# Turning the carried residual chunks with VectorE's 32x32 block transposes instead of TensorE

## The edit

For the residual chunks that are carried inside a stage (chunks 0 to 2 of the attention's output projection, of the first down projection and of the gMLP's output projection, nine in all) TensorE's eight transposes go. VectorE turns them instead, with 16 block transposes a chunk, two behind each of pieces 1 to 4 and four behind pieces 0 and 5 of the next chunk. What ScalarE does with the turned chunk moves from behind piece 1 to behind piece 6, and VectorE's gained low part from behind piece 1 to behind piece 7. The last chunk of each of these stages is turned by TensorE as before.

```diff
--- before.py
+++ after.py
@@ -467,7 +467,7 @@
                 with act.Fori(1, ND) as c:
                     for p in range(PD):
                         ahead(base, c, PD, p)
-                        if p == 1:
+                        if p == 6:
                             norm_chunk(m, c - 1)
 
             residual_rest(1, AT_SBO)
@@ -509,9 +509,9 @@
                     ahead(AT_DOWN[0], it, 2 * PF, t)
                     if t == PD and it == 0:
                         hidden_high(0, NF - 1)
-                    if t == 1 and it > 0:
+                    if t == 6 and it > 0:
                         norm_chunk(2, 2 * it - 1)
-                    if t == PF + 1:
+                    if t == PF + 6:
                         norm_chunk(2, 2 * it)
 
 
@@ -621,6 +621,19 @@
                         out=tile(xT_lo, k), in0=tp[half(k // TC)][:, (k % TC) * S:(k % TC + 1) * S],
                         scalar=cols[:, k:k + 1], in1=tile(xT_hi, k).bitcast(f32), op0=ALU.mult, op1=ALU.subtract)
                 last.then_inc(n_lo[0], 1)
+
+            def turn_residual(which, m, p, seen):
+                units = ((0, 1), (2,), (3,), (4,), (5,), (6, 7))[p] if p < 6 else ()
+                if p == 0:
+                    dve.wait_ge(res_ready[which], seen)
+                for n in units:
+                    for b in (2 * (n % 2), 2 * (n % 2) + 1):
+                        a = n // 2
+                        last = nc.vector.transpose(
+                            tp[0][b * Q:(b + 1) * Q, :].rearrange("p (k r q t) -> p k r q t", k=TC, r=RT, q=4)[:, :, :, a],
+                            res[a * Q:(a + 1) * Q, :, :].rearrange("p r (k q c) -> p k r q c", k=TC, q=4)[:, :, :, b])
+                if p == 5:
+                    last.then_inc(n_turned[m], 1)
 
             def mean_square(m, seen):
 
@@ -743,7 +756,8 @@
                 with dve.Fori(1, ND) as c:
                     for p in range(PD):
                         ahead(base, c, PD, p)
-                        if p == 1:
+                        turn_residual(which, m, p, c)
+                        if p == 7:
                             gained_low(m, c - 1, c)
                         if p == PD - 1:
                             dve.wait_ge(n_sq[m], c)
@@ -808,7 +822,9 @@
                         turn_hidden(0, NF - 1, t)
                     if it == 0 and t == PD + 1:
                         hidden_low(0, NF - 1)
-                    if t % PF == 1 and c:
+                    if c:
+                        turn_residual(1, 2, t % PF, c)
+                    if t % PF == 7 and c:
                         gained_low(2, c - 1, c)
                     if t % PF == PF - 1:
                         if c:
@@ -1116,17 +1132,14 @@
                     if p == 1 + i:
                         scores(g, i)
 
-            def residual_rest(which, m, base, hi, lo):
+            def residual_rest(which, base, hi, lo):
                 with pe.Fori(1, ND) as c:
                     for p in range(PD):
                         piece(base, c, PD, p, c, p * KP, KD, hi, lo)
-                        if p == 1:
-
-                            pe.wait_ge(res_ready[which], c)
-                            turn(tp[0], res).then_inc(n_turned[m], 1)
+                    pe.wait_ge(res_ready[which], c)
 
             pe.wait_ge(v_out, ND)
-            residual_rest(0, 1, AT_SBO, hid_hi, hid_lo)
+            residual_rest(0, AT_SBO, hid_hi, hid_lo)
 
 
             def ffn_up(layer, which):
@@ -1163,7 +1176,6 @@
                     if t % PF == 1 and t + it > 1:
 
                         pe.wait_ge(res_ready[1], it * 2 + t // PF)
-                        turn(tp[0], res).then_inc(n_turned[2], 1)
 
 
             for p in range(PD):
@@ -1221,7 +1233,7 @@
                     pe.wait_ge(y_ready, ND)
                     turn(tp[0], res).then_inc(y_turned, 1)
             pe.wait_ge(gelu_ready, 2 * ND)
-            residual_rest(2, 3, AT_GMO, hid_hi, hid_lo)
+            residual_rest(2, AT_GMO, hid_hi, hid_lo)
             ffn_up(1, 2)
             for it in range(ND // 2):
                 for t in range(2 * PF - 2):
```

## The program it belongs to

```python
def swiglu_ffn(h, w_gate_up, w_down):
    gate, up = jnp.split(h @ w_gate_up, 2, axis=-1)
    return (jax.nn.silu(gate) * up) @ w_down

h = x
for i in range(DEPTH):          # DEPTH = 2
    if i == 0:
        h = h + stick_breaking_mixer(rmsnorm(h, sb_norm[j]), sb_w_qkv[j], sb_w_o[j])
    else:
        h = h + chunked_gmlp_mixer(rmsnorm(h, gm_norm[j]), gm_w_in[j], ..., gm_w_o[j])
    h = h + swiglu_ffn(rmsnorm(h, ffn_norm[i]), ffn_w_gate_up[i], ffn_w_down[i])
return rmsnorm(h, final_norm)
```

## Where the time went without the edit

| what | value |
|---|---|
| median of 3 runs | 2131.3 us (2130.96 to 2132.09) |
| the profiled execution: its own time, its span | 2131.03 us, 2129.3 us |
| TensorE matmul busy | 2114.7 us, 99% of the span |
| VectorE busy, ScalarE busy | 1273.8 us (60%), 971.2 us (46%) |
| chain of waits | TensorE 99% |
| ScalarE high part of a piece | x751, mean 1061 ns |
| VectorE low part of a piece | x751, mean 1224 ns |
| VectorE 32x32 block transpose, 32x256 | x352, mean 456 ns |
| TensorE transpose of a 128x128 block of `res` | x128 (16 chunks of 8), median 272 ns |
| granted clock, 0 to 5 us, 5 to 9, 9 to 12, 12 to 16 | 1.00, 0.87, 0.60, 1.00 |
| TensorE busy in these windows | 3.47, 1.50, 3.00, 4.00 us |

### Its profile

How to read it: one execution, slowest core, us unless ns; L and a number is a source line. 1 busy time by engine, 2 the same in 40 slices (tenths; PEclk the granted TensorE clock), 3 DMA queues, 4 the chain that set the end, 5 groups by cost and what they waited for, 6 DMA issues and landing times.

```text
span 2129.3 us, 27482 instructions
## 1 busy us (share of the span) xinstructions
PE 2114.7 (99%) x9577; PEld 1754.8 (82%) x9577; DVE 1273.8 (60%) x1454; ACT 971.2 (46%) x1106; POOL 16.0 (1%) x29
## 2 busy tenths in 40 slices
PE   9999999999999999999999999999999999999998
PEld 7888888888888888888888888888888888888886
DVE  5556566566766666654444565556766666664444
ACT  6545555544444444444445444554444444444443
POOL 1000000000000000000000000000000000000000
PEclk9999999999999999999999999999999999999999
DMA  7555544666666666555556665566666666665554
GB/s 260 184 161 176 168 157 158 197 193 193 195 190 189 197 193 193 192 183 202 189 191 204 188 198 175 184 188 193 194 190 192 194 193 193 192 198 190 196 192 144
DMA packets 207129, 402.46 MB, mean 189 GB/s; under 512 B 12304, under 2 KB 12896, under 8 KB 206688
## 3 DMA queue, kind: packets, MB, share of 16 engines
q1 hardware_dynamic: 206352, 398.51, 60.0%
q0 software_dynamic: 688, 3.18, 0.4%
q10 hardware_dynamic: 32, 0.01, 0.0%
HBM read 399.55 MB, written 2.10 MB: 189 GB/s over the span
## 4 chain that ended last, share of the span: by engine, by line
PE 99%; DMA 0%; DVE 0%; issue 0%; ACT 0%; SPq 0%; POOLq 0%; POOL 0%; DVEq 0%; ACTq 0%
PE acc L972 32%; PE acc L974 32%; PE acc L973 32%; PE tp L982 1%; PE tp L1206 0%; DMA h<-in_x 0%; PE tp L1038 0%; PE tp L1028 0%; PE tp L1051 0%; PE tp L1029 0%; PE tp L1030 0%; PE tp L1052 0%; PE tp L1050 0%; PE acc L1249 0%; PE acc L1247 0%
## 5 line engine op out<-in xcount | busy, mean ns | idle before, releaser
L601 DVE TENSOR_TENSOR w_lo<-raw,w_hi 128x1024 fp32r<-128x1024 f32 x751 | 915.4, 1224 | 666.7 <-ACT w_hi L325 664.9
L325 ACT ACTIVATE w_hi<-raw 128x1024 fp32r<-128x1024 f32 x751 | 793.1, 1061 | 930.7 <-PE acc L974 926.1
L972 PE MATMUL acc<-w_hi,xT 128*128 128x512 f32 x2048 | 800.9, 391 | 0.0
L974 PE MATMUL acc<-w_hi,xT 128*128 128x512 f32 x2048 | 797.7, 389 | 0.0
L973 PE MATMUL acc<-w_lo,xT 128*128 128x512 f32 x2048 | 797.5, 389 | 0.0
L974 PEld LDWEIGHTS acc<-w_hi,xT 128*128 128x128 f32 x2048 | 384.7, 188 | 80.5
L972 PEld LDWEIGHTS acc<-w_hi,xT 128*128 128x128 f32 x2048 | 385.0, 188 | 78.4
L973 PEld LDWEIGHTS acc<-w_lo,xT 128*128 128x128 f32 x2048 | 384.9, 188 | 78.3
L972 PE MATMUL acc<-w_hi,hid_hi 128*128 128x512 f32 x944 | 368.5, 390 | 0.9 <-DVE hid_lo L676 0.9
L974 PE MATMUL acc<-w_hi,hid_lo 128*128 128x512 f32 x944 | 367.4, 389 | 0.0
L973 PE MATMUL acc<-w_lo,hid_hi 128*128 128x512 f32 x944 | 367.3, 389 | 0.0
(11 more groups left out here) (123 smaller groups left out, 481.4 us busy)
## 6 DMA issues: line engine op xcount, KB each, us to landing
raw<-in_ffn_w_gate_up SPq DMA_DIRECT2D x352, 512.0 KB, 4.5
raw<-in_ffn_w_down SPq DMA_DIRECT2D x176, 512.0 KB, 3.7
raw<-in_sb_w_qkv SPq DMA_DIRECT2D x95, 512.0 KB, 4.3
raw<-in_gm_w_in SPq DMA_DIRECT2D x64, 512.0 KB, 4.4
raw<-in_sb_w_o SPq DMA_DIRECT2D x32, 512.0 KB, 4.1
raw<-in_gm_w_o SPq DMA_DIRECT2D x32, 512.0 KB, 4.2
h<-in_x SPq DMA_DIRECT2D x3, 512.0 KB, 9.2
gain_bc<-in_gm_v_norm POOLq DMA_DIRECT2D x1, 1024.0 KB, 8.7
```

What stands on the lines that cost most here:

```text
L325: nc.scalar.activation(w_hi[:, p % RING], raw[:, p % RING], ACT.Copy).then_inc(hi_ready, 1)
L601: nc.vector.tensor_tensor(w_lo[:, p % RING], raw[:, p % RING], w_hi[:, p % RING].bitcast(f32), ALU.subtract).then_inc(lo_ready, 1)
L972: nc.tensor.matmul(dst, hi[:, kt, rs], w_hi[:, p % RING, k], start=(kt == 0), stop=False)
L974: last = nc.tensor.matmul(dst, lo[:, kt, rs], w_hi[:, p % RING, k], start=False, stop=(kt == K - 1))
```

## A guess before measuring

TensorE, busy 99% of the span, was taken to bound the kernel. The terms -7.9 + 14.4 + 3 = +9.5 us gave 2140.8 us, range 2134 to 2147 us.

## On the chip

The edit cost 0.58% of the run time.

| what | before | after |
|---|---|---|
| median | 2131.32 us (2130.96 to 2132.09, 4 runs) | 2143.99 us (2143.24 to 2144.35, 4 runs) |
| ratio to before | | 1.0058, 95% interval 1.0046 to 1.007 |
| profiled execution: its own time, its span | 2131.03, 2129.3 us | 2144.35, 2142.6 us |
| TensorE share of the chain of waits | 99% | 93% |
| TensorE transposes of `res` | 128 | 56 |

A forecast was written before the change was run, and what follows sets the result against it.

The forecast's parts named there:

- nine chunk transposes at 0.88 us each give 7.9 us: Nine of the sixteen chunk transposes leave TensorE; each costs 0.88 us there, so 7.9 us are gained.
- 22 pieces absorb the lag: Down projection: a piece lasts 2.72 us, low part takes 1.2, two block transposes 0.9; over 22 pieces lag is made up.
- late chain of norm work, high part, low part and gained low part: Both output projections: first chunk's gained low part ends at 25.8 us against 21.8 us; lag 5.7, then about 7 us.
- TensorE stands still for 7.2 us at each of two heads: Head of both up projections: TensorE waits about 7.2 us each for the third chunk's low part, 14.4 us.
- If the pause brings the half clock again: Behind the pause at both up projections' heads: matmuls lose some 1.5 us more at each place, 3 us.

## Review

### Why the prediction was right

The kernel became 12.7 us slower (2131.32 to 2143.99 us). **The main cause:** at the head of both up projections (before their first matmul) TensorE stands still for 7.4 us, 14.8 us in all, until VectorE has the low part of the third carried chunk times its gain (the gained low part). It then runs for some microseconds at half clock, 4.4 us; the nine transposes that it no longer does give back 7.9 us. VectorE is late because in its list the gained low part stands behind the low part of a weight piece, which waits 3.69 us for ScalarE. Moving only the gained low part ahead of it, with every instruction kept, gave 2124.86 us: 19.1 us less, which is all of the loss and 6.4 of the 7.9 us of gain.

- *TensorE bounds the kernel, and nine chunk transposes at 0.88 us each give 7.9 us.* It held. With one statement moved the kernel took 6.4 us less than before, and two pauses of 0.7 us are left in it: 7.9 - 1.4 = 6.5. With the down projection alone changed (three of the nine) it took 2129.47 us, 1.8 us less, with an interval that ends at no change; in its trace the down projection itself is 2.7 us shorter, 0.9 us a chunk.
- *The block transposes fit beside the low parts in the middle pieces, and 22 pieces absorb the lag.* It held in the down projection, which became 2.7 us shorter without a new wait, and the block transposes took 456 ns as before. In the output projections it missed in part: with the lag that VectorE has in the third carried chunk, two low parts of weight pieces came late in each, four waits and about 1.1 us. The sum had nothing for them.
- *In chunks of 8 pieces the late chain of norm work, high part, low part and gained low part ends 4 us after the chunk, then later with each chunk: 5.7 us, 7 us.* It held within 0.3 us: after the first carried chunk the gained low part ended 3.9 us behind the chunk's end, after the second 5.9, after the third 7.3. The two parts were told apart by a kernel that put only ScalarE's norm work behind piece 6 and VectorE's gained low part behind piece 7, and left the transposes to TensorE: 2142.86 us, with a pause of 3.3 us at each head. So place and order make 3.3 us of each pause, and what is left, 4.1 us, came with moving the transposes to VectorE, which lags by them.
- *TensorE stands still for 7.2 us at each of two heads, 14.4 us.* It held: 7.24 and 7.25 us of idle time were measured, 14.8 us by the starts of the matmuls.
- *If the pause brings the half clock again, 1.5 us more at each place, 3 us.* The mechanism held and the size was too small: 2.3 and 2.1 us, 4.4 in all. The prediction took it from the windows of granted clock at the kernel's start (0.87 and 0.60). Filling the pause with 28 useless matmuls, which leaves its length as it is, kept the clock at 1.00 and took 4.7 us off.

The sum was 9.5 us and is 12.4 us from the trace: 0.4 us more from the pauses, 1.4 from the clock, 1.1 from the small waits. All three misses go the same way, so none hid another. Direction, main cause and place were right, and the term mis-sized most was the clock behind a pause.

For the clock, the Trainium skill's page "TensorE: Matmul & The Clock Gate", section "Why this matters for your kernels", advises against longer idle gaps between bursts of matmuls, as they bring back the half rate. The traces agree: behind 7.2 us and behind 3.1 us of idle TensorE matmuls ran 0.43 us apart, behind 0.7 and 0.9 us they went on 0.23 us apart.

### What to carry to other kernels

Work taken off the bounding engine pays only if its result still arrives in time where that engine next needs it. Before moving such work, add up the in-order chain behind it, chunk after chunk, until the first wait that needs it: here, for the first carried chunk, 25.8 us of chain against 21.8 us of chunk. In an engine's list, put what the bounding engine waits for ahead of an instruction that waits for a third engine: one statement was worth 19.1 us here. A pause of TensorE also has a second price, 1.7 to 2.8 us of half clock here, on top of its own length.

### What the runs showed of the hardware that was not expected

- The half clock behind a short pause cost about as much as behind a long one, and the short one varied more: behind 3.1 us of idle time it cost 2.8 us at the first head and 1.7 us at the second, behind 7.2 us it cost 2.3 and 2.1 us. In the case of 1.7 us the first two steps between matmuls (0.34 and 0.23 us) were those of full pace and the slow ones came behind them; in the other three the very first step was slow, 0.59 us.
- The granted clock of a window and the pace of matmuls can differ. At the very start of the changed kernel's profiled execution the windows say 1.00, and yet the matmuls start 0.43 us apart until 13.50 us, where those of the kernel before do so until 10.98 us with 0.58 beside them. From the kernel after, the windows and TensorE's timeline:

```profile
8.00:12.00 4.00, 4.00 (x12) 3.33 (x13) 3.10 (x5) 1.82 (x4) 0.00 (x0) 1.00 1.04 369
```

```profile
9.66 0.63 PE L990 MATMUL acc<-w_hi,xT 128*128 128x512 f32 x1
10.09 0.63 PE L988 MATMUL acc<-w_hi,xT 128*128 128x512 f32 x1
```

So the steps between matmuls are the surer sign in these traces. This part varies from execution to execution and moved the end by 1.1 us here, which is as much as the spread of the runs of one kernel (2130.96 to 2132.09 us).
